# Two feed-forward layers in fp32: the first two products of the second weight-chunk pair are issued ahead of the third product of the first

**Profile.** The page is one execution under the profiler, slowest core; times in us unless marked ns, Lnnn a source line. Parts: engine busy times, 40 slices in busy tenths (PEclk is TensorE's granted clock), DMA queues, the critical chain, the costliest instruction groups (busy, mean ns, idle before and its releaser), DMA issues.

```text
span 2904.7 us, 36602 instructions
## 1 busy us (share of the span) xinstructions
PE 2745.9 (95%) x14773; PEld 2107.0 (73%) x14773; DVE 1232.5 (42%) x2317; ACT 615.6 (21%) x1188; POOL 485.4 (17%) x515
## 2 busy tenths in 40 slices
PE   7999988888997999999999998999999999999998
PEld 4676755676853778887878776588886685788883
DVE  2073761665353111111132586366663102666651
ACT  2102022332413111111131255121110121211100
POOL 2161501645611000000010015101100001011110
PEclk9999998999998999999999999999999999999999
DMA  9211142343245989998972200122221320322220
GB/s 370 101 44 44 32 153 107 102 146 120 101 179 210 351 319 329 335 331 318 330 242 68 64 1 1 58 88 87 87 80 51 113 73 30 122 87 87 80 80 29
DMA packets 214916, 403.18 MB, mean 139 GB/s; under 512 B 13650, under 2 KB 123778, under 8 KB 205570
## 3 DMA queue, kind: packets, MB, share of 16 engines
q1 hardware_dynamic: 207586, 375.15, 37.6%
q10 hardware_dynamic: 4896, 17.83, 1.6%
q0 software_dynamic: 2304, 8.39, 0.7%
HBM read 369.88 MB, written 31.46 MB: 138 GB/s over the span
## 4 chain that ended last, share of the span: by engine, by line
PE 72%; issue 20%; DVE 3%; ACT 2%; DMA 2%; POOL 1%; SPq 0%; ACTq 0%; POOLq 0%; DVEq 0%
PE ps L2984 18%; PE ps L724 8%; PE ps L1770 6%; PE ps L3058 5%; PE ps L3041 4%; PE ps L2521 4%; PE ps L3262 4%; PE ps L716 3%; PE ps L2678 2%; PE ps L1198 2%; PE ps L415 2%; PE ps L1212 2%; PE ps L796 2%; DMA ring<-in_w_mod 1%; PE ps L2702 1%
## 5 line engine op out<-in xcount | busy, mean ns | idle before, releaser
L2078 PEld LDWEIGHTS ps<-arena,ring 128*128 128x128 f32 x2944 | 334.1, 193 | 14.6 <-issue 10.5
L2078 PE MATMUL ps<-arena,ring 128*128 128x128 f32 x2944 | 334.4, 276 | 3.7 <-DMA ring<-in_w_gate 3.7
L2984 PE MATMUL ps<-arena 128*128 128x256 f32 x1056 | 240.9, 386 | 8.3 <-DVE arena L3140 8.3
L2984 PEld LDWEIGHTS ps<-arena 128*128 128x128 f32 x1056 | 204.5, 194 | 37.6 <-issue 8.7
L724 PE MATMUL ps<-hT,ring 128*128 128x512 f32 x384 | 172.1, 603 | 4.6 <-ACT ring L1337 2.0
L1770 PE MATMUL ps<-ring,hT 128*128 128x512 f32 x384 | 169.6, 597 | 3.5 <-ACT gate L2831 2.3
L2096 PE MATMUL ps<-ring,arena 128*128 128x512 f32 x368 | 164.0, 598 | 1.8
L2984 PE MATMUL ps<-hT,ring 128*128 128x256 f32 x704 | 159.1, 379 | 0.0
L3058 PE MATMUL ps<-ring,arena 128*128 128x512 f32 x352 | 151.7, 592 | 0.0
L2984 PEld LDWEIGHTS ps<-hT,ring 128*128 128x128 f32 x704 | 133.6, 190 | 18.1
L2367 DVE TENSOR_TENSOR arena<-arena,ps 128x512 f32<-128x512 f32 x23 | 15.8, 687 | 304.9 <-PE ps L2078 304.9
(11 more groups left out here) (515 smaller groups left out, 4458.6 us busy)
## 6 DMA issues: line engine op xcount, KB each, us to landing
ring<-in_ada_w SPq DMA_DIRECT2D x48, 1024.0 KB, 4.9
ring<-in_w_gate SPq DMA_DIRECT2D x46, 1024.0 KB, 6.7
ring<-in_w_up SPq DMA_DIRECT2D x46, 1024.0 KB, 5.9
ring<-in_w_down SPq DMA_DIRECT2D x46, 1024.0 KB, 4.9
ring<-in_ffn_w_up SPq DMA_DIRECT2D x44, 1024.0 KB, 5.1
ring<-in_w_mod SPq DMA_DIRECT2D x24, 1024.0 KB, 6.5
ring<-in_w_in SPq DMA_DIRECT2D x18, 1024.0 KB, 7.5
ring<-in_attn_w_in SPq DMA_DIRECT2D x14, 1024.0 KB, 6.8
```

The lines of the kernel that those rows point to most:

```text
L2078: last = pe.matmul(ps[:, t, f * P:(f + 1) * P], w[:, k, f * P:(f + 1) * P], xg[:, 4 * c + k, :], start=(c == 0 and k == 0 and f == 0), sto ...
L2984: last = pe.matmul(ps[:, u % 8, 0:HTOK], a[:, k, :], b[:, k, :], start=(k == 0), stop=(k == KD // 2 - 1))
```

**Timings so far.**

| | us |
|---|---|
| median of 3 runs | 2915.42 (2908.72 to 2917.31) |
| profiled execution, its own time | 2906.42 |
| its span | 2904.7 |
| PE busy | 2745.9 (95%) |
| DVE / ACT / POOL busy | 1232.5 / 615.6 / 485.4 |
| chain that ended last | PE 72%, issue 20%, DVE 3% |
| up-products' matmuls (L2984), 2464 records in all | 1869.8 to 2752 from the span's start, in two layers |

**Reference program.**

```python
# DEPTH_2 = 2 layers; x: (1, 512, 1024) fp32; w_up: (1024, 5632); w_down: (2816, 1024)
x = x + g1 * y_lat                                   # output of attention (l = 0) or of sgu_mixer (l = 1)
x = x + g2 * conv_ffn(modulate_2(rms_norm_2(x, ffn_norm[l]), sh2, sc2), w_up[l], conv_w[l], conv_b[l], w_down[l])

def conv_ffn(h, w_up, conv_w, conv_b, w_down):
    S = h.shape[1]
    z = h @ w_up
    zp = jnp.pad(z, ((0, 0), (1, 1), (0, 0)))
    z = conv_w[0] * zp[:, :S] + conv_w[1] * zp[:, 1:S + 1] + conv_w[2] * zp[:, 2:] + conv_b
    g, u = jnp.split(z, 2, axis=-1)
    return (jax.nn.silu(g) * u) @ w_down
```

**Change tried.** The up-products of a layer get an explicit order. Before: all seven of chunk 0, then all seven of chunk 1, and so on, the first two of chunk 0 ahead of the turns of the last token tile. After: products 0 and 1 of chunk 0 (in the same place), then products 0 and 1 of chunk 1, then products 2 to 6 of chunk 0, products 2 to 6 of chunk 1, and from chunk 2 on as before. Products 0 and 1 of chunk 1 no longer stand behind the waits for the last token tile's `hT`. PSUM banks go by the place in the new order. `pe_ffn_ahead` now takes two weight chunks from the ring. VectorE makes the weight sums of chunk 2 after the first two additions of chunk 1 and not ahead of them.

```diff
+        UP_ORDER = ([(0, 0), (0, 1), (1, 0), (1, 1)] + [(n, p) for n in range(2) for p in range(2, 7)]
+                    + [(n, p) for n in range(2, 2 * NPAIR) for p in range(7)])
+        UP_AT = {np_: u for u, np_ in enumerate(UP_ORDER)}
...
         def pe_ffn_ahead(pe, W, l):
 
-            w = W.take(KD)
-            up_chunks[l] = [(w, W.taken)]
+            up_chunks[l] = []
+            for n in range(2):
+                w = W.take(KD)
+                up_chunks[l].append((w, W.taken))
+            w = up_chunks[l][0][0]
             pe.wait_ge(s["h2_act"], renormed(2 + 2 * l, 2))
             pe.wait_ge(s["h2_dve"], renormed(2 + 2 * l, 2))
...
             pe.wait_ge(s["gated"], 8 * (1 + l) + 8)
-            pe.wait_ge(s["h2_act"], renormed(2 + 2 * l, NX))
-            pe.wait_ge(s["h2_dve"], renormed(2 + 2 * l, NX))
-            for n in range(PAIRS):
-                if n:
+            for u, (n, p) in enumerate(UP_ORDER):
+                if u < 2:
+                    continue
+                if u == 4:
+                    pe.wait_ge(s["h2_act"], renormed(2 + 2 * l, NX))
+                    pe.wait_ge(s["h2_dve"], renormed(2 + 2 * l, NX))
+                if n >= 2 and p == 0:
                     w = W.take(KD)
                     chunks.append((w, W.taken))
...
+                if u >= 8:
+                    n_b, p_b = UP_ORDER[u - 8]
+                    if p_b == 0:
+                        pe.wait_ge(s["first_out"], FIRSTS * l + n_b + 1)
+                    else:
+                        pe.wait_ge(s["part_out"], 6 * (PAIRS * l + n_b) + p_b)
+                if p == 2:
+                    pe.wait_ge(s["sums_ready"], SUMS * l + n + (2 if n else 1))
+                if (n, p) == (0, 3):
+                    pe.wait_ge(s["sums_ready"], SUMS * l + 2)
+                up_product(pe, W, u, *seven_products(chunks[n][0], n)[p])
+                if p == 6:
+                    W.done()
...
-                if n + 1 < PAIRS:
+                if n + 1 < PAIRS and n != 1:
                     weight_sums(v, ch, l, n + 1).then_inc(s["sums_ready"], 1)
                 v.wait_ge(s["first_out"], FIRSTS * l + n + 1)
                 v.tensor_tensor(out[0][0], product(1), up_first[n % 2], ALU.add).then_inc(s["part_out"], 1)
                 v.tensor_tensor(up_part2, product(2), up_first[n % 2], ALU.add).then_inc(s["part_out"], 1)
+                if n == 1:
+                    weight_sums(v, ch, l, n + 1).then_inc(s["sums_ready"], 1)
```

More of the change, by code:

```diff
@@ L3101, in act_ffn @@
             for n in range(PAIRS):
-                u = 7 * n
+                u = UP_AT[n, 0]
                 a.wait_ge(s["up_ps"], PRODUCTS * l + u + 1)
@@ L3174, in dve_ffn @@
             for n in range(PAIRS):
-                u = 7 * n
-                up0 = PRODUCTS * l + u
                 out = [[up_raw[:, n % 2, i, h * HTOK:(h + 1) * HTOK] for h in range(2)] for i in range(2)]
                 def product(p):
-                    v.wait_ge(s["up_ps"], up0 + p + 1)
-                    return ps[:, (u + p) % 8, 0:HTOK]
-                if n + 1 < PAIRS:
+                    v.wait_ge(s["up_ps"], PRODUCTS * l + UP_AT[n, p] + 1)
+                    return ps[:, UP_AT[n, p] % 8, 0:HTOK]
+                if n + 1 < PAIRS and n != 1:
                     weight_sums(v, ch, l, n + 1).then_inc(s["sums_ready"], 1)
```

**After the run.** The edit hardly moved the run time (-0.49%).

The kernel after takes 2896.17 us (median of five runs, 2895.52 to 2899.33), the kernel before, beside it, 2915.42 us (2908.72 to 2917.68). The ratio is 0.9951, 95% interval 0.994 to 0.9962: faster by 0.49%, or 14.3 us of 2915.42 (11.1 to 17.5 by the interval).

The account below looks back on a forecast made before the run. TensorE was taken to bound the kernel where the change acts. Per layer 3.5 + 2.9 - 0.6 = 5.8 us, 11.5 us for both layers, gave 2904 us, range 2899 to 2911 us.

Parts of the forecast that it names:

- moved work: At each layer's start, two products move into TensorE's 4.16 us idle time: about 3.5 us a layer won.
- half clock saved: Products behind TensorE's idle time run at full clock, not 0.5: some 2.9 us of slow running a layer vanish.
- a wait uncovered: Product 3 of chunk 0 waits for the last token sum, which ends at 1881.7 us: about 0.6 us lost.
- The hole's rest: TensorE's idle time after the last token tile's turns shrinks from 4.16 us to about 0.7 us.
- A second weight chunk that has not landed: Taken ahead of the turns, it delays some 9 us a layer: about 2922 us; chance of slower 0.03.
- The clock falling all the same: At the layer's start the granted clock still falls: only some 7 us won, 2908.5 us; the main doubt.

**Why the prediction was right, and where its sizes were off.**

- **Main cause.** The kernel is faster because two products, which need neither the last token tile nor the token sums, run while TensorE otherwise waited 4.16 us for VectorE (the hole) at the start of each feed-forward layer. With the same new order but these two products held behind the wait, the kernel took 2909.95 us against 2910.35 us of the kernel before, ratio 0.9994 (0.9984 to 1.0005); in the wait, 2896.17 us, ratio 0.9951 (0.994 to 0.9962).
- **Two parts, as forecast.** The forecast was 5.8 us a layer: 3.5 us of moved work, 2.9 us of half clock saved, less 0.6 us for a wait uncovered. The measure is the start of product 2 (the third) of the second weight chunk, counted from the start of the last token tile's turns (its eight transposes): 20.22 us before and 14.54 us after, so 5.68 us. With throwaway products in the wait and nothing moved, the same point stood at 18.00 us. So the clock, less the uncovered wait, gave 20.22 - 18.00 = 2.22 us (forecast 2.3), and the moved work 18.00 - 14.54 = 3.46 us (forecast 3.5).
- **The clock.** Before, the granted clock was 0.50 (1.2 GHz) behind the 4.16 us without a matmul, and came back to 1.00 (2.4 GHz) within the three products behind it, which took 8.25 us; three such products take 5.34 us at full clock. After, with gaps of 0.34 us and 0.75 us there, it is 1.00 throughout. The throwaway products show that having matmuls in the wait does this, whether or not their result is used: the kernel was faster with 16 matmuls more (ratio 0.9974, 0.9962 to 0.9987). The Trainium skill, "TensorE: Matmul & The Clock Gate", section "Why this matters for your kernels", advises leaving no long idle gap between bursts of matmuls, as the clock otherwise returns to half rate; this case's traces agree at 4.16 us.
- **The uncovered wait.** The last token sum was there 2.25 us after product 2 of the first chunk started (1881.69 and 1879.44 us before). At half clock product 2 lasted longer than that: its first 1.76 us held about four of its eight matmul records. At full clock it does not: product 3 waits 0.34 us, and starts 2.30 us after product 2, where products that wait for nothing start 1.73 us apart (products 5 and 6 of the first chunk after, at 1886.32 and 1888.05 us). The difference, 0.57 us, is the 0.6 us forecast.
- **The hole's rest.** The forecast left 0.7 us of idle time in the hole; it is 0.34 us ahead of product 2 and about 0.1 us behind the turns. This changes nothing in the sum, because product 2 waits for VectorE's token sum either way and starts 5.23 us after the turns in both kernels.
- **What could have gone wrong.** The forecast named two ways to win less or lose. A second weight chunk that has not landed, at 2922 us, did not occur: TensorE shows no wait for a load ahead of the up-products, and so no run shows the delay of some 9 us that it was priced by. The clock falling all the same, at 2908.5 us, did not occur either.
- **The time itself.** Forecast 2904 us (2899 to 2911). The ratio on the median of before gives 2915.42 x 0.9951 = 2901.1 us, inside the range, while the after runs' own median of 2896.17 us lies below it. As a forecast of the medians' difference the sum was too small, 11.5 us against 19.3 us. About 5 us of the 19.3 lie in the median that the forecast started from: sixteen further runs of the kernel before have a median of 2910.35 us, 14.2 us above 2896.17, which is what the ratio says (14.3 us). The traces place 11.35 us in the two layers, close to the 11.5 us forecast. The kernel with throwaway products shows a like excess, 7.6 us by the ratio and 4.4 us in the traces. What the other 3 us of the ratio are made of was not settled: its lower end, 11.1 us, admits 11.35 us, and runs of the kernel before spread from 2905.22 to 2917.68 us. Whether a median falls inside the range is thus in part luck, as this spread alone is as wide as the range (12 us).

**What to carry to other kernels.**

Where TensorE waits at a stage's start for inputs that another engine is still making, look in later steps for products whose operands are already there, and issue them into the wait; check that their buffers and banks come free in the new order. Where the trace shows the granted clock fall in such a hole, price it twice: by its own length, and by the half-rate products behind it. Here the second was two fifths of the gain (2.22 of 5.68 us), and it can be tested alone by throwaway matmuls.

**What the runs showed of the hardware.**

Matmuls whose result is thrown away made a kernel faster: 16 more, in two holes of 4.16 us, and 2.22 us gained per hole. Also not expected was how far the program spreads ahead of the change: with the same work, the last turns of the first layer began at 1873.99, 1874.21, 1875.23, 1876.10 and 1884.33 us in five profiled runs of five kernels. Of the 10.1 us between the kernel before and the slowest of these (the one with the moved products held behind the wait), 6.0 us arose in one stretch of the same work, far ahead of the change: 51.19 us from 379.31 us at a granted clock of 0.97 before, 57.17 us from 381.33 us at 0.85 there, and TensorE's busy time differs by the same 6.0 us (43.38 and 49.36). So part of the spread is the clock falling to half in one run where it held in another. Counted from the last turns, both layers repeat to within 0.1 us (14.54 and 14.54 us after, 20.22 and 20.21 us before), so a change of 0.4% was sized better from such landmarks than from spans.
